# 352 instead of 384 tokens through dense expert tables, 64 instead of 32 by gathered rows

**Profiler page.** One profiled execution on the slowest core, in us unless ns is written; L12 is line 12 of the kernel. 1 busy time (PEld: TensorE's weight loads), 2 busy tenths in 40 slices (PEclk: granted clock), 3 DMA queues, 4 the chain that ended last, 5 costly groups with the idle time before them and its releaser, 6 DMA issues.

```text
span 1708.0 us, 27390 instructions
## 1 busy us (share of the span) xinstructions
PE 1668.6 (98%) x10625; PEld 1602.8 (94%) x10625; DVE 1184.0 (69%) x2276; ACT 664.9 (39%) x1055; POOL 1132.4 (66%) x677
## 2 busy tenths in 40 slices
PE   8999999999999999999999999999999999999997
PEld 3899878797999999999999999999999999999996
DVE  4340334645778789899888888446887888888745
ACT  2545222433334333343433443335444444444432
POOL 1677321132335889887677667778989799989952
PEclk9999999999999999999999999999999999999999
DMA  8555212134214889989999999979999999999951
GB/s 278 206 164 158 77 63 80 45 132 148 75 63 127 293 273 317 337 266 327 353 358 351 360 353 361 337 301 358 405 391 399 371 407 402 402 409 398 400 194 65
DMA packets 192706, 461.27 MB, mean 270 GB/s; under 512 B 21185, under 2 KB 99009, under 8 KB 192449
## 3 DMA queue, kind: packets, MB, share of 16 engines
q1 hardware_dynamic: 79872, 242.31, 39.9%
q0 software_dynamic: 46080, 167.79, 26.3%
q10 hardware_dynamic: 66624, 49.42, 8.7%
HBM read 407.64 MB, written 51.83 MB: 269 GB/s over the span
## 4 chain that ended last, share of the span: by engine, by line
PE 90%; DVE 6%; POOL 2%; issue 1%; DMA 1%; ACT 1%; SPq 0%; DVEq 0%; POOLq 0%
PE ps L936 58%; PE ps L699 18%; PE ps L947 5%; PE ps L719 2%; PE ps L728 1%; POOL tLo L655 1%; POOL ug L665 1%; PE ps L909 1%; DMA raw<-in_w 1%; PE ps L840 1%; PE ps L862 0%; PE ps L850 0%; PE ps L794 0%; POOL mLo L649 0%; DVE hLo L1322 0%
## 5 line engine op out<-in xcount | busy, mean ns | idle before, releaser
L655 POOL TENSOR_TENSOR tLo<-tab,tHi 128x1024 fp32r<-128x1024 f32 x256 | 624.9, 2442 | 144.8 <-ACT tHi L1187 141.8
L1187 ACT CAST tHi<-tab 128x1024 fp32r<-128x1024 f32 x256 | 267.9, 1046 | 288.1 <-PE ps L936 263.9
L936 PE MATMUL ps<-hHi,tLo 128*128 128x384 f32 x1024 | 346.6, 339 | 4.0 <-POOL tLo L655 3.3
L936 PE MATMUL ps<-actHi,tLo 128*128 128x384 f32 x1024 | 342.3, 334 | 1.6 <-POOL tLo L655 1.6
L936 PE MATMUL ps<-hHi,tHi 128*128 128x384 f32 x1024 | 342.2, 334 | 0.0
L936 PE MATMUL ps<-hLo,tHi 128*128 128x384 f32 x1024 | 342.2, 334 | 0.0
L936 PE MATMUL ps<-actLo,tHi 128*128 128x384 f32 x1024 | 342.1, 334 | 0.0
L936 PE MATMUL ps<-actHi,tHi 128*128 128x384 f32 x1024 | 342.0, 334 | 0.0
L643 POOL TENSOR_TENSOR wLo<-raw,wHi 128x1024 fp32r<-128x1024 f32 x53 | 128.3, 2421 | 290.2 <-ACT wHi L1019 290.2
L1588 DVE SCALAR_TENSOR_TENSOR ug<-ug,ps 128x1024 f32<-128x1024 f32 x160 | 190.3, 1217 | 52.4 <-DMA ug<-in_urows,eidx 47.6
L1598 DVE SCALAR_TENSOR_TENSOR ps<-ug,act_s,ps 128x1024 f32<-128x1024 f32 x158 | 202.6, 1282 | 5.4 <-DVE ps L1598 0.5
(11 more groups left out here) (357 smaller groups left out, 2488.7 us busy)
## 6 DMA issues: line engine op xcount, KB each, us to landing
tab<-in_tab SPq DMA_DIRECT2D x256, 512.0 KB, 6.6
raw<-in_w SPq DMA_DIRECT2D x101, 512.0 KB, 4.2
gate_scratch<-stage ACTq DMA_DIRECT2D x48, 512.0 KB, 6.6
gt<-gate_scratch SPq DMA_DIRECT2D x32, 768.0 KB, 6.5
gelu_scratch<-ga ACTq DMA_DIRECT2D x112, 192.0 KB, 5.8
gin<-gelu_scratch SPq DMA_DIRECT2D x112, 192.0 KB, 9.0
ug<-in_urows,eidx POOLq DMA_INDIRECT x160, 6.9
ug<-in_vrows,eidx POOLq DMA_INDIRECT x160, 7.5
```

The lines of the kernel that those rows point to most:

```text
L655: pool.tensor_tensor(tLo[:, n % SPL], tab[:, n % TABS], tHi[:, n % SPL].bitcast(F32), ALU.subtract).then_inc(s_tlo, 1)
L936: last = mm(ps[:, bank, 0:TD], w, x[:, k, 0:TD], start=first, stop=end)
L1187: nc.scalar.copy(tHi[:, n % SPL], tab[:, n % TABS]).then_inc(s_thi, 1)
```

**Timings so far.**

- time, median of 3 (lowest to highest): 1708.79 us (1706.66 to 1709.91)
- span of the profiled execution: 1708.0 us
- TensorE busy, granted clock: 1668.6 us (98%), at full speed throughout
- VectorE busy: 1184.0 us (69%)
- ScalarE busy: 664.9 us (39%)
- GpSimd busy: 1132.4 us (66%)
- DMA: 461.27 MB, mean 270 GB/s
- chain that ended last: TensorE 90%, VectorE 6%

**Task.**

```python
def peer(h, w_pq, sub_keys, u_tab, v_tab):          # 8 heads, 128 x 128 experts, top 16
    q = (xb @ w_pq).reshape(-1, 8, 2, 128)
    s = einsum('thpd,phnd->thpn', q, sub_keys)
    s1, i1 = top_k(s[:, :, 0], 16); s2, i2 = top_k(s[:, :, 1], 16)
    cand, cidx = s1[..., :, None] + s2[..., None, :], i1[..., :, None] * 128 + i2[..., None, :]
    top, pos = top_k(cand.reshape(..., 256), 16); eidx = take_along_axis(cidx, pos)
    gate = softmax(top)
    a = einsum('thkd,td->thk', u_tab[eidx], xb)
    return einsum('thk,thkd->td', gelu(a) * gate, v_tab[eidx])
x = x + gate2 * peer(...)                            # then a final RMSNorm
```

**Patch.** The dense tokens become 352 (`TD`), the gathers 192 instead of 160 for each side (`PB` 64 instead of 32). The last 64 tokens sit twice on the 128 partitions instead of four times. Gate steps become 44 instead of 48, and the times at which gathers, dots and row adds happen are set anew. The product of the one-hots with the gates moves from VectorE to ScalarE (8 activations with a scale for each step). In the second pass two successive products stay in one PSUM accumulation, in four output tiles at a time, so that VectorE adds to the residual half as often; the GELU staging bank is one instead of two. Of the low parts of tables from 132 on every fourth (31 in all) is made by VectorE.

```diff
-TD = T - P - TS
+TB64 = 64
+TD = T - P - TB64
-PB = P * TS // P
+PB = TB64
+GB = P // TB64
+HB = PH // GB
-L2_DOTS = [0, 11, 22, 32, 46]
-N_SHUF = 52
-G_FIRST, G_SPAN = 53, 60
-N_SWAP = 39
+L2_DOTS = [0, 14, 28, 43, 58]
+N_SHUF = 60
+G_FIRST, G_SPAN = 62, 49
+N_SWAP = 65
-N_FOLD = NCH + 40
+N_FOLD = NCH + 120
...
+N_GATED = 170
+def by_vector(n):
+    return n >= NCH + 4 and n % 4 == 1
+def dots_by_step(st):
+    if st < 4:
+        return min(PB, L2_DOTS[-1] + 2 * (st + 1))
+    return PB + (st - 3) * (N_GATED - PB) // (NSTEP - 4)
 def sparse_until(n):
     if n < NCH:
-        return min(NDOT, L2_DOTS[-1] + 2 * NSTEP + 2 * (n - G_FIRST - G_SPAN))
-    return NDOT + max(0, min(NDOT, (n - N_GELU) * 10 // 7))
+        return min(NDOT, N_GATED + (n - G_FIRST - G_SPAN + 1) * 3 // 2)
+    return NDOT + max(0, min(NDOT, (n - N_GELU) * 10 // 6))
...
-        def late_bank(n):
-            return (0, 1, 6, 7)[n % 4]
+        def late_bank(s):
+            return (0, 5, 1, 5, 6, 5, 7, 5)[s % KT]
+        def act_bank(c):
+            return 4 + c % 2 if c < GRP else 4
+        def flushed_by(s):
+            return s // 2 if s <= NCH - KT else (NCH - KT) // 2 + s - (NCH - KT)
...
 # GpSimd
             for n in range(NT):
-                lo_part(n)
+                if not by_vector(n):
+                    lo_part(n)
...
 # TensorE, second pass
-                if n >= NCH + 4:
-                    pe.wait_ge(s_flush, n - NCH - 3)
-                product(n, actHi[g % 2], actLo[g % 2], late_bank(n), None if n > NCH else 1)
+                s = n - NCH
+                if s % 2 and s > 1:
+                    pe.wait_ge(s_flush, flushed_by(s - 1))
+                product(n, actHi[g % 2], actLo[g % 2], late_bank(s), None if n > NCH else 1,
+                        s % 2 == 1 or s < KT, s % 2 == 1 or s >= NCH - KT)
...
 # ScalarE, gate steps
+                for st in gate_steps(n + 1):
+                    act.wait_ge(s_oh, st + 1)
+                    if st >= 2:
+                        act.wait_ge(s_gmm, 2 * (st - 1))
+                    for t in range(STEP_TOK):
+                        c = STEP_TOK * st + t
+                        last = f(w1[:, st % 2, t, :], oh1[:, t, :], ACT.Identity, scale=gate[:, c:c + 1])
+                    last.then_inc(s_w1, 1)
 # ScalarE, second pass
+                if c < NCH:
+                    act_hi(c)
                 if c + 1 < NCH:
                     gelu_copy(c + 1)
-                if c < NCH:
-                    act_hi(c)
...
 # VectorE, gate steps
-                    v.wait_ge(s_oh, st)
-                link(tt(oh1[:], keys_, over(idx12[:, 0, at_], P), ALU.is_equal))
-                tt(w1[:, st % 2], oh1[:], over(g_cols[:, at_], P), ALU.mult).then_inc(s_oh, 1)
+                    v.wait_ge(s_w1, st)
+                tt(oh1[:], keys_, over(idx12[:, 0, at_], P), ALU.is_equal).then_inc(s_oh, 1)
 # VectorE, second pass
+            def vector_lo(n):
+                v.wait_ge(s_thi, n + 1)
+                tt(tLo[:, n % SPL], tab[:, n % TABS], tHi[:, n % SPL].bitcast(F32), ALU.subtract).then_inc(s_tlv, 1)
             for s in range(NCH):
                 c = s + GRP
                 if c < NCH:
                     act_32(c)
-                if s:
+                if s and (s % 2 == 0 or s > NCH - KT):
                     flush(s - 1)
-                sparse(sparse_until(NCH + s))
-                if s == N_FOLD - NCH:
-                    samples_out()
+                sparse(sparse_until(NCH + s) - 1)
                 if c < NCH:
                     act_lo(c)
+                sparse(sparse_until(NCH + s))
+                if by_vector(NCH + s + 2) and s + 2 < NCH:
+                    vector_lo(NCH + s + 2)
```

More of the change, by code:

```diff
@@ L101, with lo_count @@
 N_LASTGATE = G_FIRST + (NSTEP - 1) * G_SPAN // NSTEP
+N_GATED = 170
 N_YT = NCH + 121
 S_YX = 122
+def by_vector(n):
+    return n >= NCH + 4 and n % 4 == 1
+def lo_count(n, vector):
+    return sum(by_vector(i) == vector for i in range(n + 1))
 def gate_steps(n):
     return [st for st in range(NSTEP) if G_FIRST + st * G_SPAN // NSTEP == n]
+def dots_by_step(st):
+    if st < 4:
+        return min(PB, L2_DOTS[-1] + 2 * (st + 1))
+    return PB + (st - 3) * (N_GATED - PB) // (NSTEP - 4)
 def sparse_until(n):
     if n < NCH:
-        return min(NDOT, L2_DOTS[-1] + 2 * NSTEP + 2 * (n - G_FIRST - G_SPAN))
-    return NDOT + max(0, min(NDOT, (n - N_GELU) * 10 // 7))
+        return min(NDOT, N_GATED + (n - G_FIRST - G_SPAN + 1) * 3 // 2)
+    return NDOT + max(0, min(NDOT, (n - N_GELU) * 10 // 6))
 def item_time(q):
     early = L2_DOTS[-1]
-    if q < PB:
-        return 7 + q
     if q < early:
-        return N_SWAP + (q - PB) * 9 // (early - PB)
-    if q < early + 2 * NSTEP:
-        return G_FIRST + (q - early) // 2 * G_SPAN // NSTEP
+        return 13 + q * 48 // early
+    if q < N_GATED:
+        return G_FIRST + min(st for st in range(NSTEP) if dots_by_step(st) > q) * G_SPAN // NSTEP - 1
     if q < NDOT:
-        return G_FIRST + G_SPAN + (q - early - 2 * NSTEP) // 2
-    return N_GELU + (q - NDOT) * 7 // 10
+        return min(n for n in range(G_FIRST, NCH) if sparse_until(n) > q) - 1
+    return N_GELU + (q - NDOT) * 6 // 10 - 1
 def gathers(m):
-    return [q for q in range(NIT) if max(item_time(q) - (L2_DOTS[-1] <= q < L2_DOTS[-1] + 2 * NSTEP or q >= NDOT), 8) == m]
+    return [q for q in range(NIT) if item_time(q) == m]
 def build(nc, a, o):
@@ L271, in build @@
         sc = at("sc", [P, NST, HP, NKEY], Z_AT)
-        sc_b = at("sc_b", [P, 4, NKEY], Z_AT + 32768)
-        q_b = at("q_b", [P, 2, P], Z_AT + 34816)
+        sc_b = at("sc_b", [P, 2 * HB, NKEY], Z_AT + 32768)
+        q_b = at("q_b", [P, 2, P], Z_AT + 36864)
         h_b = at("h_b", [P, 2, KT, P], SPL_AT + 16384, F32R)
@@ L276, in build @@
         m16 = at("m16", [P, NST, HP, PK], Z_AT + 45312)
-        m16_b = at("m16_b", [P, 4, PK], Z_AT + 49408)
-        ix = at("ix", [P, NST, HP, PK], Z_AT + 50432, mybir.dt.uint16)
-        ix_b = at("ix_b", [P, 4, PK], Z_AT + 52480, mybir.dt.uint16)
+        m16_b = at("m16_b", [P, 2 * HB, PK], Z_AT + 52480)
+        ix = at("ix", [P, NST, HP, PK], Z_AT + 49408, mybir.dt.uint16)
+        ix_b = at("ix_b", [P, 2 * HB, PK], Z_AT + 51456, mybir.dt.uint16)
         keys = at("keys", [P, HP, NKEY], TAB_AT + 2 * 4096)
@@ L283, in build @@
         ug = at("ug", [P, UG, D], SPL_AT)
[L284 to L288, removed]
+        ga = [at(f"ga{i}", [P, TD], (SPL_AT + 24576, SPL_AT + 24576 + 4 * TD, pos_sq + 6912)[i]) for i in range(3)]
+        idx12 = at("idx12", [P, 2, TD], SPL_AT + 27392)
+        a_s = at("a_s", [P, NDOT], SPL_AT + 30208)
+        act_s = at("act_s", [P, NDOT], SPL_AT + 30976)
+        eidx = at("eidx", [P, NDOT], SPL_AT + 31744, U32)
         peer_end = Z_AT + 59392
@@ L291, in build @@
         identR = at("identR", [P, P], cmask_at, F32R)
-        fold = at("fold", [P, TS], SPL_AT + 32640)
+        fold = at("fold", [P, TB64], SPL_AT + 32512)
         zp = [Z_AT]
@@ L315, in build @@
         eqb = peer("eqb", [P, PK, 2 * PH * PK], BF16)
-        ssum = peer("ssum", [P, NST * PH + 2])
+        ssum = peer("ssum", [P, NST * PH + HB])
         assert zp[0] <= Z_AT + 45312
@@ L324, in build @@
         w1 = peer("w1", [P, 2, STEP_TOK, P])
+        gate = at("gate", [P, TD], Z_AT + 52736)
         oh1 = at("oh1", [P, STEP_TOK, P], pos_sq + 1024)
@@ L335, in build @@
         actLo = [actLo0, at("actLo1", [P, GRP, TD], H_AT + 12288, F32R)]
-        ysm = at("ysm", [P, KT, TS], H_AT + 26624)
+        ysm = at("ysm", [P, KT, TB64], H_AT + 26624)
         y_b = peer("y_b", [P, D])
@@ L460, in build @@
         s_tlo = sem("table_lo_ready")
+        s_tlv = sem("table_lo_ready_by_vector")
         s_prod = sem("table_product_done")
@@ L464, in build @@
         s_oh = sem("one_hots_ready")
+        s_w1 = sem("one_hots_gated")
         s_gmm = sem("gate_product_done")
@@ L556, in table @@
             def table(n):
-                if n >= TABS:
-                    sp.wait_ge(s_tlo, n - TABS + 1)
+                if n >= TABS and by_vector(n - TABS):
+                    sp.wait_ge(s_tlv, lo_count(n - TABS, True))
+                elif n >= TABS:
+                    sp.wait_ge(s_tlo, lo_count(n - TABS, False))
                 sp.dma_start(tab[:, n % TABS], a["tab"][n].rearrange("p (k e) -> p k e", k=KT)).then_inc(s_tab[n % TABS], 16)
@@ L925, in sparse_h, with product @@
                 last.then_inc(s_hr, 1)
-            def product(n, hi_in, lo_in, bank, ready=None):
-                pe.wait_ge(s_tlo, n + 1)
+            def product(n, hi_in, lo_in, bank, ready=None, opens=True, closes=True):
+                if by_vector(n):
+                    pe.wait_ge(s_tlv, lo_count(n, True))
+                else:
+                    pe.wait_ge(s_tlo, lo_count(n, False))
                 for k in range(KT):
@@ L933, in product @@
                         pe.wait_ge(s_alo, ready + k)
```

(62 more changed lines are left out.)

14 lines of the change are left out of this document (6 added, 8 removed).

**Predicted.** TensorE was taken to bound both table passes, with DMA traffic and VectorE limiting the gain. The sum was 1709 - 95 (TensorE) + 49 (second pass) + 23 (gate stretch) + 5 (retrieval) = 1691, say 1690 us; range 1650 to 1725.

**After the run.** Slower: a run takes 1.4% more time than it did.

The changed kernel takes 1733.64 us, median of four runs (1727.3 to 1735.85), against 1708.47 us for the kernel before: a ratio of 1.0135, 95% interval 1.0122 to 1.0147. It is 1.35% slower. The profiled execution took 1735.85 us and its span is 1734.1 us, 26.1 us over the 1708.0 us before.

What follows compares the result with a forecast made beforehand.

Steps and rivals of the forecast that it cites:

- What TensorE saves: On TensorE, about 87 us less over the 256 tables and 8 us less from four fewer gate steps.
- The second pass: Queues at 415 GB/s make a table take 4.23 us, not 3.81; over 117 tables 49 us come back.
- the next wall: If the queues give all asked, VectorE binds the second pass near 4.05 us a table; kernel about 1650 us.
- a low part on VectorE: VectorE's second-pass work, 3.85 us a table, counts a quarter of a low part of about 1.2 us.
- The gate stretch: Some 112 MB of traffic beside 49 tables; at 380 GB/s the stretch takes 23 us more.
- The early stretch: The earlier, larger retrieval on VectorE may hold the first gate step 5 us.
- The way to slower that was named: Queues stay at 398 GB/s (second pass) and 347 (gates); 71 and 51 us return, about 1741 us; slower 0.22.

**Why the prediction was wrong.**

The forecast was 1690 us, faster by 1.1%, range 1650 to 1725 us; measured were 1733.6 us, slower by 1.35%.

**The main cause.** The change takes 82 us from TensorE's 256 table products and 7 us from its gate steps, and 116 us come back, the largest part by traffic: it puts 64 more gathers of 128 rows on DMA queues that were nearly full. In the second pass this alone takes back all that the change saved there: the queues give 413 GB/s, flat, and the pass takes 542.7 us instead of 536.8 us before. With only the table loads cut in half the pass fell to 522.8 us; with only VectorE's dots and row adds cut to an eighth of their columns it stayed at 541.4 us. In the gate stretch the same traffic made the stores land in 11.3 us instead of 6.4 us and held ScalarE in its issue for up to 7.5 us; with half the table bytes there the time from the transposes to the second pass fell from 388.7 to 363.9 us. With the table bytes halved in both places and VectorE's dots and row adds cut short, the kernel took 1663.9 us.

**What TensorE saves: right.** Forecast 87 us by scaling the columns and 8 us from four gate steps. A table went from 4.16 to 3.84 us, 82 us in all, and four steps of 1.8 us are 7 us: 89 us instead of 95.

**The second pass: right.** Forecast were 415 GB/s and 49 us given back. Measured are 413 GB/s and 46.9 us. The forecast named VectorE as the next wall near 4.05 us a table; with the traffic cut the pass ran at 4.08 us. One thing was missing in that term: a low part on VectorE was put at 1.2 us, and takes 1.22 us only when GpSimd is making none. When it is, VectorE's part ends 1.09 us after GpSimd's does. The mean was 1.36 us in the changed kernel and 2.15 us with half the table bytes, where 27 of 31 met.

**The gate stretch: wrong, the largest miss.** The step was to divide the stretch's 112 MB by 380 GB/s, which "takes 23 us more". It treated traffic as a volume divided by a rate. Measured, 47.3 us were lost from the transposes to the second pass, at a mean of 357 GB/s around the gate steps (peaks of 414). TensorE stood idle for 29.1 us of this stage, 2.0 us before. The queues were not full all the time (slices of this window show 112 to 414 GB/s): when a store is late, ScalarE is stopped in its next issue, then the gating, VectorE's dots, the gathers and GpSimd's low parts stop one after the other, and the queues run dry behind them. This is where a mean over a stretch hides a chain. About half of the loss is traffic by the run with half tables (24.8 us). VectorE has a small part at most: with its dots and row adds cut short everywhere this stage took 380.8 us, and 382.8 us with only the dots ahead of it cut. The gating's new place has no net part: back on VectorE the kernel took 1738.7 us, since VectorE was then busy 311 of 316 us. How much the hold of ScalarE costs by itself is not shown: no run issued the stores from another engine and left the rest.

**TensorE's clock: not in the sum at all.** In the gate stretch before, TensorE never paused and the granted clock was 1.00. After, it was 0.93 over 316 us. At two levels, 2.4 and 1.2 GHz, a mean of 0.93 is 44 us at the lower one, in which work of at most 22 us is lost. TensorE was busy in 35 of them, so an estimate is 18 us. With the 27 us of added idle time that makes 45 of the 47 us: over a third of the loss is the price of pausing and not the pauses themselves. The early stretch paid it too: its clock was 0.97, 18 us at the lower level, where before it was 1.00. By the Trainium skill (TensorE: Matmul & The Clock Gate, Part 1: The HAM clock gate) TensorE's clock depends on how busy it has been; the row of matmuls 0.29 us apart after a pause of 6.88 us agrees.

**The early stretch: wrong in size, and a path left out.** Forecast were 5 us for the earlier and larger retrieval, all as a wait for the first gates; 21.7 us were lost, of which 9.8 us is TensorE's wait for the retrieved gates. Its waits for GpSimd's low parts grew from 3.3 to 9.2 us, and the lower clock cost about 5 us (TensorE was busy in 10 of the 18 us). With the dots of this stretch cut to 128 columns 7.1 us came back. The low parts and gathers on GpSimd, 3.59 and 1.94 us beside VectorE's wide operations instead of 2.4 and 0.95, had slack in a table of 4.16 us and have less in one of 3.84 us that also has more gathers. This path, from VectorE's retrieval over GpSimd to TensorE, is in no term of the forecast; no run took it away, so its share is read from the trace alone.

**The sum.** 1709 - 95 + 49 + 23 + 5 = 1691 was forecast; with the measured terms it is 1708 - 89 + 47 + 47 + 22 = 1735. The 24 us in the gate stretch and the 17 us in the early one make the miss, with 6 us less saved. The way to slower that was named, queues that give no more than before, had 1741 us as its time and 51 us for the gate stretch. That the measured time lies near is luck in good part. In the second pass the queues gave 413 GB/s and not the 398 it took, and the early stretch lost 22 us and not 5. In the gate stretch the rate did stay near the old one (362 GB/s over the gate steps, 347 before), but with VectorE's items cut short the queues gave 369 GB/s around them, and single slices 414: the old rate was no bound of theirs.

**What to carry to other kernels.**

Work moved from a bound engine to gathers is paid in the queues. Before trading columns for bytes, set the bytes of each stage against the rate that its own slices reach. The share of busy DMA doesn't tell how much is left: it was 1.01 at 398 GB/s in the second pass before, 1.03 at 413 GB/s after, where the queues bound, and 1.00 at 375 GB/s with the table bytes halved and VectorE's dots and row adds cut short, where TensorE was busy 391 of 400 us. Where an engine both issues stores and computes in a loop that others wait for, a late landing stops its computing too: read the landing times of its stores and the longest issue, not the mean rate. A pause of TensorE can cost more than its length, since it can come back at half clock. And two engines whose instructions hold each other up have to be timed together: a duration taken where they don't meet is too short where they do.

**What the runs showed of the hardware.**

A single DMA issue on ScalarE's queue lasted up to 7.54 us (0.33 us as a rule) after three gate stores that took 11.4 to 17.2 us to land; with VectorE doing the gating, and gate stores landing in 8.0 us, none took over 0.47 us around the gate steps. One core moved 413 GB/s in the mean over 380 us (slices of 380 to 419), mixed from direct loads and gathered rows. The Trainium skill (DMA: Bandwidth & Descriptors, Measured (HBM→SBUF, 128 partitions)) has 425 GB/s for 16 MB in one stream, a little above what these mixed queues gave. VectorE's subtraction of two SBUF tiles of 128 x 1024 float32 took 1.22 us alone. Begun while GpSimd did the same on another table, it ended 1.09 us after GpSimd's, which kept its 2.41 us; the other way round, a GpSimd subtraction begun beside a wide VectorE operation on two SBUF tiles ended 2.2 to 2.3 us after that.
